# Local keys' probabilities turned on TensorE, layer 2's modulation by quarters in layer 0's output stage, and the first tile loaded alone

## What was changed

Four things change.

1. **The probabilities of local keys are turned on TensorE.** The DMA transpose of an S unit covers only the 512 context columns (4 blocks of 128 in place of 6 or 7). A new step L multiplies each of the 2 or 3 local blocks of `P` by the identity into a PSUM bank, and a new step LE copies the result into `PT` on ACT. L stands after A(k+2), LE after C(k+1), both for unit k-1. V waits for both the transpose and LE; C(u) waits for the transpose and L of u-4. L takes its bank from the ring that the projections use; banks of `out` and `nst` are now given when a step is placed.
2. **Layer 2's modulation** leaves layer 1. Its six blocks are read as 24 quarters of 128x1024 fp32 into two small buffers `AQ` (steps `adl` on POOL's queue and `adq` on PE and DVE), two such steps after each `out` of layer 0's output stage, from its second tile on. The load of quarter q waits until PE has used quarter q-2. The host lays the modulation's weights out anew so that a quarter is contiguous.
3. **The start.** POOL's first weight load waits for tile 0 of x, and its load number 5 for tile 2. In layer 0's input loop the squares of tile ti+2 come ahead of the modulation of tile ti+1, and their sums right after the first GLU of tile ti.
4. **SP's order in the conv stage.** For chunks from 2 on, the eight reads into `U8` are issued at `ob` of chunk n-2, after the write of `od`, and no longer at `ub`.

```
         self.ada = [(i, b) for i in (0, 1, 3) for b in range(6)]
...
+    def quarters(self, j):
+
+        for q in range(2):
+            yield dict(k="adl", j=j, q=q)
+        for q in range(24):
+            yield dict(k="adq", j=j, q=q, bank=self.next_bank())
+            if q + 2 < 24:
+                yield dict(k="adl", j=j, q=q + 2)
...
+                yield from itertools.islice(head, 1)
                 yield from itertools.islice(tail, 5)
                 if ti < 4:
                     yield self.glu_tile(i, 0, ti)
+                yield from head
                 yield from tail
-                yield from itertools.islice(head, 1)
                 if ti < 4:
                     yield self.glu_tile(i, 1, ti)
-                yield from head
...
+        quarters = self.quarters(2) if i == 0 else iter(())
...
             if late:
                 for s in mixed(gates, outs):
...
                     yield s
-                    if s["k"] == "out" and s["m"] >= 2 and late:
-                        yield from late.pop(0)
+                    if s["k"] == "out":
+                        yield from itertools.islice(quarters, 2)
+                        if s["m"] >= 2 and late:
+                            yield from late.pop(0)
...
-                    if i == 1 and n < 6:
-                        fill.insert(len(fill) // 2, "ada")
...
                 yield dict(k="A", x=units[k + 2], sb=units[k + 2]["sb"])
+            if k >= 1 and units[k - 1]["kind"] == "S":
+                units[k - 1]["lb"] = self.next_bank()
+                yield dict(k="L", x=units[k - 1])
...
                 yield dict(k="C", x=units[k + 1], sb=units[k + 1]["sb"])
+            if k >= 1 and units[k - 1]["kind"] == "S":
+                yield dict(k="LE", x=units[k - 1])
...
+            def read_stream(i, n):
+                w = stream_width(i)
+                sp.wait_ge(("ubw", i, n))
+                if n >= 2:
+                    sp.wait_ge(("convdone", i, n - 2))
+                src = ud_d[n % 2][:, 0:8 * w].rearrange("(g c) (s t) -> s c g t", g=8, s=8)
+                for q in range(8):
+                    sync.dma_start(out=U8F[n % 2][16 * q:16 * q + 16, 0:8 * w].rearrange("c (g t) -> c g t", g=8),
+                                   in_=src[q]).then_inc(*up16("u8_%d" % (n % 2), ("u8", i, n)))
...
+                    if n < 2:
+                        read_stream(i, n)
...
                     sync.dma_start(out=od_d[n % 2][:, 0:8 * w], in_=O8F[:, 0:8 * w]).then_inc(*up16("obw", ("obw", i, n)))
+                    if n + 2 < NCH:
+                        read_stream(i, n + 2)
...
-                    u, nchunk = x["u"], x["nk"] // 128
+                    u, nchunk = x["u"], 8 if x["kind"] == "P" else 4
...
+                    if idx == 0:
+                        po.wait_ge(("xl", -1, 0))
+                    elif idx == NWB + 1:
+                        po.wait_ge(("xl", -1, 2))
...
+                elif k == "adl":
+                    j, q = s["j"], s["q"]
+                    if q >= 2:
+                        po.wait_ge(("adq", j, q - 2))
+                    pool.dma_start(out=AQ[q % 2], in_=WSRC["ada"][6 * j + q // 4][:, 1024 * (q % 4):1024 * (q % 4) + 1024]).then_inc(
+                        *up16("adl%d" % (q % 2), ("adl", j, q)))
...
+                elif k == "adq":
+                    j, q, bank = s["j"], s["q"], s["bank"]
+                    pe.wait_ge(("adl", j, q), ("sct",))
+                    bank_free(bank)
+                    for c in range(NCH):
+                        mm = tensor.matmul(PS(bank[0])[:, 0:2], lhsT=AQ[q % 2][:, 128 * c:128 * c + 128], rhs=SCT[:, c, :],
+                                           start=(c == 0), stop=(c == NCH - 1))
+                    mm.then_inc(*up("adq", ("adq", j, q)))
...
+                elif k == "L":
+                    x = s["x"]
+                    u, bank = x["u"], x["lb"]
+                    pe.wait_ge(("pn", u), ("idb",))
+                    bank_free(bank)
+                    for c in range(x["nk"] // 128 - 4):
+                        mm = tensor.matmul(PS(bank[0])[:, 128 * c:128 * c + 128], lhsT=P[u % 4][:, 512 + 128 * c:640 + 128 * c], rhs=IDB[:],
+                                           start=True, stop=True)
+                    mm.then_inc(*up("lturned", ("lt", u)))
...
-                    pe.wait_ge(*[("pt", y["u"]) for y in xs])
+                    pe.wait_ge(*[("pt", y["u"]) for y in xs], *[("le", y["u"]) for y in xs if y["kind"] == "S"])
...
+                elif k == "LE":
+                    x = s["x"]
+                    u, bank = x["u"], x["lb"]
+                    m = x["nk"] // 128 - 4
+                    ac.wait_ge(("lt", u))
+                    if x["vs"] >= 3:
+                        ac.wait_ge(("vset", x["vs"] - 3))
+                    scalar.activation(out=PT[:, x["vs"] % 3, x["half"], 4:4 + m, :],
+                                      in_=PS(bank[0])[:, 0:128 * m].rearrange("p (c m) -> p c m", m=128), func=AF.Copy).then_inc(
+                        *up("lcopy", ("le", u), ("bank", *bank)))
```

More of the change, by code:

```diff
@@ L215, in order @@
     def order(self):
-        self.ada = [(i, b) for i in range(DEPTH) for b in range(6)]
+        self.ada = [(i, b) for i in (0, 1, 3) for b in range(6)]
         for ti in range(3):
@@ L382, in conv_layer @@
         yield from [x for y in late for x in y]
+        yield from quarters
     def spread(self, i, ti):
@@ L518, in na_layer, with placed @@
         while ready is not None:
-            yield from ready["steps"]
+            yield from self.placed(ready)
             ready = next(tail, None)
+    def placed(self, packet):
+        self.ring = packet.get("ring", self.ring)
+        for s in packet["steps"]:
+            if s["k"] in ("out", "nst"):
+                s["bank"] = self.next_bank()
+            yield s
     def sbank(self, k):
@@ L1149, in act_program @@
             kolast = {}
+            kinds = {s["x"]["u"]: s["x"]["kind"] for s in steps if s["k"] == "C"}
             for s in steps:
@@ L1567, in make_in_maps @@
     ident = np.eye(128, dtype=np.float32)
-    ada_w = np.stack([b for i in range(4) for b in _blocks(a["ada_w"][i])])
+    ada_w = np.stack([np.ascontiguousarray(b.reshape(128, NCH, 4, 128).transpose(0, 2, 1, 3)).reshape(128, 4096)
+                      for i in range(4) for b in _blocks(a["ada_w"][i])])
     cwi, nwi = a["conv_w_in"], a["na_w_in"]
```

60 lines of the change are left out of this document (39 added, 21 removed).

## The program it belongs to

```
# conv layer (0, 2)
a, b, z = split(h @ w_in, 3)
u = a * sigmoid(b)
u = depthwise_conv31(u) + dw_b
u = silu(layer_norm(u)) * silu(z)
out = u @ w_out
# attention layer (1, 3), 16 heads of 64
q, k, v, z = split(h @ w_in, 4)
# prompt tokens: softmax(q k^T) v over their own 256 tokens
# sample tokens, blocks of 4 rows x 16 columns of the grid:
s_loc = q k_loc^T + bias, masked     # 8 rows x 16 columns around the query
s_ctx = q k_ctx^T                    # 512 cached context keys
p = softmax([s_loc, s_ctx])
o = p_loc v_loc + p_ctx v_ctx
out = (o * silu(z)) @ w_out
```

## Baseline

| | |
|---|---|
| Median of 3 runs | 2296.04 us |
| The profiled execution's own time | 2303.23 us |
| Its span, slowest core (core 1) | 2301.6 us |
| Spans of the 8 cores | 2240.5 to 2301.6 us |
| Busy share PE, DVE, ACT, POOL | 73%, 49%, 38%, 25% |
| PE weight loads | 46% |
| DMA moved | 275.77 MB, mean 120 GB/s |
| Chain that ended last | PE 37%, DMA 25% (16% of the span in transposes), DVE 10%, ACT 7% |

### Its profile

One profiled execution on the slowest core, in us unless ns is written; L12 is line 12 of the kernel. 1 busy time (PEld: TensorE's weight loads), 2 busy tenths in 40 slices (PEclk: granted clock), 3 DMA queues, 4 the chain that ended last, 5 costly groups with the idle time before them and its releaser, 6 DMA issues.

```text
span 2301.6 us, 36465 instructions; the slowest of 8 cores (2240.5 to 2301.6 us)
## 1 busy us (share of the span) xinstructions
PE 1678.0 (73%) x11444; PEld 1066.0 (46%) x11444; DVE 1132.9 (49%) x2308; ACT 865.8 (38%) x1776; POOL 572.8 (25%) x607
## 2 busy tenths in 40 slices
PE   0577986987877847866676797978875866868755
PEld 0344553555544534443344454546652534544444
DVE  0233231556365745765675332415625665757753
ACT  0431112445454534544443321225434543636411
POOL 1013544322503103030000135552350303122000
PEclk9867788888988978988887798979888887979976
DMA  9417764335589789788865656742458898788543
GB/s 163 128 37 149 138 143 109 111 104 136 105 140 115 128 90 133 129 121 109 121 132 123 158 108 153 156 119 74 116 119 104 127 103 97 126 109 126 115 121 99
DMA packets 427722, 275.77 MB, mean 120 GB/s; under 512 B 329488, under 2 KB 407568, under 8 KB 419856
## 3 DMA queue, kind: packets, MB, share of 16 engines
q1 hardware_dynamic: 351168, 118.85, 32.5%
q0 software_dynamic: 26448, 95.22, 24.9%
q10 hardware_dynamic: 49920, 59.38, 8.0%
HBM read 207.79 MB, written 54.59 MB: 114 GB/s over the span
## 4 chain that ended last, share of the span: by engine, by line
PE 37%; DMA 25%; DVE 10%; issue 9%; ACT 7%; POOL 4%; SPq 4%; another core or an unknown queue 3%; ACTq 1%; DVEq 0%; POOLq 0%
DMA ARENA<-ARENA 16%; PE PS L958 6%; PE PS L1056 4%; PE PS L1035 4%; PE PS L1067 3%; DMA ud<-ARENA 3%; PE PS L1045 3%; PE PS L938 3%; PE PS L1003 2%; DMA GT<-od 2%; ACT SQ L1163 2%; DVE ARENA L1427 2%; DMA od<-ARENA 2%; PE PS L947 2%
## 5 line engine op out<-in xcount | busy, mean ns | idle before, releaser
L1307 ACT ACTIVATE ARENA<-PS,ST 128x896 bf16<-128x896 f32 (+1 forms) x296 | 291.2, 984 | 404.7 <-DMA ARENA<-ARENA 233.0
L1453 DVE TENSOR_REDUCE ST<-PS 128x1 f32<-128x896 f32 (+1 forms) x296 | 313.7, 1060 | 64.4 <-PE PS L1106 61.1
L1035 PE MATMUL PS<-GT,WB 128*128 128x256 bf16 (+3 forms) x1536 | 241.7, 318 | 13.3 <-DVE GT L1415 7.1
L958 PE MATMUL PS<-HT,WB 128*128 128x400 bf16 (+3 forms) x1152 | 247.5, 383 | 1.3 <-ACT HT L1182 1.3
L1104 PE MATMUL PS<-ARENA,IDB 128*128 128x384 bf16 (+1 forms) x296 | 101.6, 343 | 189.9 <-ACT ARENA L1307 141.0
L1056 PE MATMUL PS<-HT,WB 128*128 128x512 bf16 (+1 forms) x896 | 207.2, 378 | 1.1 <-ACT SQ L1286 1.1
L889 POOL DMA_DIRECT2D ARENA<-GT x256 | 138.9, 559 | 269.1 <-ACT GT L1241 261.3
L1035 PEld LDWEIGHTS PS<-GT,WB 128*128 128x128 bf16 x1536 | 159.8, 107 | 86.1 <-issue 23.1
L1126 PE MATMUL PS<-ARENA 128*128 128x256 bf16 (+1 forms) x608 | 103.0, 299 | 104.0 <-DMA ARENA<-ARENA 88.9
L1464 DVE TENSOR_SCALAR ARENA<-ARENA,ST 128x896 bf16<-128x896 bf16 (+2 forms) x424 | 160.9, 399 | 36.3 <-DVE ST L1459 1.4
L958 PEld LDWEIGHTS PS<-HT,WB 128*128 128x128 bf16 x1152 | 121.2, 106 | 121.0 <-issue 34.9
(11 more groups left out here) (104 smaller groups left out, 2779.7 us busy)
## 6 DMA issues: line engine op xcount, KB each, us to landing
WB<-ada_w POOLq DMA_DIRECT2D x24, 1024.0 KB, 12.0
ARENA<-GT POOLq DMA_DIRECT2D x176, 48.0 KB, 3.5
WB<-cab POOLq DMA_DIRECT2D x8, 1024.0 KB, 16.3
WB<-nwa POOLq DMA_DIRECT2D x8, 1024.0 KB, 10.0
WB<-nwb POOLq DMA_DIRECT2D x8, 1024.0 KB, 12.2
ARENA<-tm POOLq DMA_DIRECT2D x16, 480.0 KB, 6.4
ARENA<-xs SPq DMA_DIRECT2D x4, 1616.0 KB, 36.5
ARENA<-xs ACTq DMA_DIRECT2D x4, 1600.0 KB, 11.5
```

Of the source, the lines that this page charges most:

```text
L958: mm = tensor.matmul(PS(bank[0])[:, :nt], lhsT=WB[w % NWB][:, c, col0:col0 + 128], rhs=HT[:, c, t0:t0 + nt], start=(c == 0), stop=(c == NC ...
L1035: mm = tensor.matmul(PS(bank[0])[:, :nt], lhsT=WB[w % NWB][:, n, (m % 4) * 128:(m % 4 + 1) * 128], rhs=rhs, start=(n == 0), stop=(n == NCH ...
L1307: scalar.activation(out=P[u % 4][:, 0:x["nk"]], in_=ps[:, 0:x["nk"]], func=AF.Exp, bias=STT[u % 4][:, 0:1], scale=1.0, accum_out=STT[u % 4 ...
L1453: vector.reduce_max(out=STT[u % 4][:, 0:1], in_=ps[:, 0:x["nk"]], axis=AX.X, negate=True).then_inc(*up("max", ("max", u)))
```

## Expected

Attention layers bound by TensorE and its partners between weight loads and DMA engines behind them, the start by a transfer. -27-20+20-65-30+50 = -72 takes the profiled 2303.23 to 2231, as median 2224 us; range 2145 to 2275.

## On the chip

Faster: a run takes 5.5% less time than it did.

The changed kernel took 2209.64 us (median of 4 runs, 2179.07 to 2270.89) against 2305.22 for the kernel before (4 runs). The ratio is 0.945, with an interval of 0.933 to 0.957. Measured a second time beside the last experiments it came out at 0.941 (0.933 to 0.949). The ratios leave out executions in which one die was held back, so they are the numbers to go by; the undisturbed executions of the changed kernel lie at 2177 to 2183 us. I forecast 2224, with a range of 2145 to 2275. The direction is right and the time is in the range. The attention layers gained more than I had, and the quarters cost more, so that two large errors had opposite signs.

The account below looks back on a forecast made before the run.

Parts of the forecast that it names:

- The start: Layer 0's input: tile 0 lands alone and squares leave the loop, so GLU's last part starts at 130: -27 us.
- the 6 us: Layer 0's input loop: allowance for tile 3 being issued while POOL's loads 5 to 7 run, 6 us.
- SP's order: Conv stages: `od` no longer waits behind `ud` and eight issues; 14 us in layer 0, 6 in layer 2: -20.
- The quarters: Layer 0's output stage: chained small loads add 25 us, of which DVE's backlog covers some: +20 us (0 to +120).
- Layer 1: Layer 1's attention: fewer weight loads and lighter transposes cut ACT's 143.8 us wait by four pairs at 19.7: -65 us.
- A: The forecast itself, all terms as summed: 2224 us, own range 2175 to 2270, chance 0.58.
- B: Rival, attention layers: behind a load each transpose waits its turn whatever its size; -2 in all, 2294 us, chance 0.14.
- C: Rival, attention layers: remaining transposes overtake the loads, three quarters of the waits go; -152 in all, 2144 us, chance 0.14.
- Layer 3: Layer 3's attention: lighter transposes save 10 us of waiting in each of three pairs of loads: -30 us.
- The cost of turning: Attention layers: 824 new TensorE matmuls at 0.055 us, some at the lower clock: +50 us; ACT's copies at nothing.
- D: Rival, attention units: each new matmul costs its full 0.239 us, 197 in place of 50; +75, 2371 us, chance 0.07.
- E: Rival, layer 0: the start gains nothing behind POOL's load and the quarters cost 80; +15, 2311 us, chance 0.07.

Follow-up runs that it names:

- the early kernel: Changed kernel with two quarter steps behind every output-projection group from the second tile on, not only in the fifth and sixth tile: 0.937, 2176.66 us.

## Looking back

### Why the prediction was right, and where it was not

The sum was -72 us. The stage table says -110, and the slowest cores of the two profiled executions differ by 124. That 2224 still lies near owes something to luck: the attention layers gave 98 us where the sum had 45, and the quarters took 46 where it had 20.

**The start**, -27: measured -36. The chain of the first 47 us came out within 1 us. The squares and their sums did leave the loop. Tile 3 did come late behind POOL's loads (8.25 us), as the 6 us had it. The last GLU part began at 122.75 instead of 130: without tile 3's wait the four tiles took 10 us each, not 12.

**SP's order**, -20: measured -14 and -9, and -11 and -9 alone. TensorE's wait of 12.00 us in rows 14 is still there (13.03 at 185 us); the one of 10.17 at that place is gone.

**The quarters**, +20: measured +46. This is the term that was mis-sized. The place was misread, and the early kernel shows that this mattered little (218.0 us against 221.6). The step of 2.8 us a quarter was about right: the loads land after 5.4 us, the early quarters stand 3.0 us apart in the second and third tile, and where the changed kernel has them back to back (552.43 to 568.78) it is 2.7. Two other parts were wrong. The waits were put at 25 us less a cover by DVE's backlog. On core 7 the early kernel has 31.5: the first quarter waits 5.86 us, since nothing is loaded ahead of it, one waits 6.46, and the other 14 waits are 1.4 us each, my figure, with nothing taken off. In the changed kernel, where nine quarters have nothing over them, they are 42. And I had put the moved matmuls at no time of their own in this stage, while TensorE's busy time there rose by 12 us (from 146 without quarters to 159, medians of the cores), 4 of them without the loads. The other side of the move was in layer 1's term with 25 us (143.8 less four pairs at 29.7): measured, 17 once the turning is there, and 41 alone.

**Layer 1**, -65 with 28 of the cost of turning (22 in layer 3) against it, so -37: measured -84. The wait for transposes went to 41 us on the slowest core (24 to 33 on the others), where A had 80, B 119 and C 36. Here rival C was right in size. The burst behind two loads, which was the argument against C, did not stay: over the cores the longest landing was 23 to 34 us before and is 9 to 16 with the turning alone, and ACT's longest wait for one was 11 to 17 us and is 3 to 6. That the transposes overtake the loads, as C has it, is not shown. The turning alone gives 69 us here and 23 in layer 3, 92 after its own price. My two terms came to 95 before that price, but 25 of them were for the loads that leave, so the bytes alone stood at 70 and were too small. By the Trainium skill (Advanced Engine Details and Errata, X-Bar Transpose), which has transposing DMAs as fast as regular ones, the two terms would have been about 50, an estimate. The trace does not agree: the turning alone gave 92. **Layer 3**, -30 and +22: measured -14, with waits of 57.7 us, near A's 60 (54 to 64 over the cores, 52 to 83 in the second measurement). The two layers differ in how the loads of a pair stand: 5.9 us apart in layer 3 (the two rows of POOL above), 8.2 in layer 1 (639.53 and 647.74). No run here changes that distance, so why C holds in one layer and A in the other stays open.

**The cost of turning**, +50: about 15 by leaving it out, and nothing measurable for doubling it. The price per matmul was right (six in 0.50 us). What I missed is that hardly any of such a sum reaches the path when the path runs through ACT's wait for a transpose, and that TensorE's granted clock in the units would rise. The products of the next head pair of 512 columns in layer 1, before and now:

```profile
L1056 PE MATMUL PS<-HT,WB 128*128 128x512 bf16 x336 | 84.9, 399 | 0.0
```

```profile
L1116 PE MATMUL PS<-HT,WB 128*128 128x512 bf16 x336 | 79.4, 379 | 0.0
```

The granted clock of layer 1's units was 0.85 to 0.87 before and is 0.91 to 0.93 now (cores 4 to 7); without the turning matmuls, with the same light transposes, it is 0.87 to 0.88, and with them doubled 0.91 to 0.93. So the clock is higher with the turning matmuls than without them, and busy time did not rise by 50 us: leaving the turning out takes 35 off (1671 to 1635, medians of the cores), which is near the 45 of rows 10, and all the rest takes 22 us less busy time than in the kernel before (1658). The Trainium skill (TensorE: Matmul & The Clock Gate, PE-mode transpose) has some 275 ns for a 128x128 transpose in TensorE's transpose mode within a kernel. The matmuls here are ordinary ones against the identity; the trace has a mean of 230 ns for one, and 0.33 us for three in a row.

**The rivals.** B is excluded by the turning alone (0.950, where it has no gain). D by the doubled matmuls. E: half right, the quarters cost 46 of the 80 it has, but the start gave its full gain. C: right in layer 1 and not in layer 3, about half of the gap between A and C: 2179 lies between 2224 and 2144.

### What to carry to other kernels

A wait that is caused by bytes in flight can fall faster than the bytes: 43% fewer bytes in the transposes took two thirds of layer 1's waits, and the work that TensorE and ACT got in return, both with waits of their own, came nearly free. Before a second remedy for the same wait is added, its price is to be set against what the first one left: here moving the loads away was worth 41 us alone and 17 after the turning, for a price of 45 in either case. A chain of small loads with two buffers did run at its landing time halved (2.7 us for 5.4); what the sum has to add is the first load, which nothing covers, the quarters that stand behind the last work, and the longer busy time beside the chain (12 us here). Where such a step stands is read off the branch that emits it.

### What the runs showed of the hardware

- The same identity product of 128 columns takes 0.11 us each in a row of three and 0.083 in a row of six, pipeline ends included, while its group's mean shows 230 ns. A mean of one is no price in a row.
- TensorE's granted clock, between its two levels of 1.2 and 2.4 GHz, rose in layer 1's units from 0.84 of the full clock (72% busy) to 0.93 (83%), and was 0.93 with the turning matmuls doubled (87%). In the last 119 us of the output stage it was 0.65 with the waits for quarters (58% busy), and 0.77 for the same matmuls without these loads (74%). The busy share alone does not give it: over the whole output stage TensorE was busy for 72% in the changed and in the early kernel on core 7, at 0.75 and at 0.84.
- With the transposes' bytes at 4/7 and the big loads at their old places, the exponent's waits in layer 1 fell from 115 to 124 us to 35 to 46 on the same four cores. Over the eight cores the longest landing of a transpose in layer 1 went from 23 to 34 us before to 9 to 16.
